# Fewer row buffers for the expert gathers in the last quarter of layer 0

## The edit

The index `i` counts the 1,024 gathers of layer 0 in the order of their issue. From position 748, which is tick 380, to the list's end of layer 0, a gather may take only buffers 0 to 10. Layer 1 has all 16 again. What is gathered, and in which order, stays the same.

```diff
         for i, gather in enumerate(gathers[0] + gathers[1]):
             kind, e = gather
             tick = 10000 if i >= 500 else i if i < V_LATER else (i + V_LATER) // 2
-            r = min((r for r in range(ROWS) if tick >= ROW_FREE_AT[r]), key=lambda r: (held_by[r][0], r))
+            few = 2 * 380 - V_LATER <= i < len(gathers[0])
+            r = min((r for r in range(11 if few else ROWS) if tick >= ROW_FREE_AT[r]), key=lambda r: (held_by[r][0], r))
             row_of[gather], row_before[gather], row_count[gather] = r, held_by[r][1], held_by[r][2] + 1
             held_by[r] = (i, gather, held_by[r][2] + 1)
```

## The program it belongs to

```python
def block(hb):                       # 128 tokens
    ...
    g = jax.nn.softmax(best, axis=-1)
    u = expert_u[expert]             # 128 tokens x 8 heads x 16 rows of 1024 f32
    v = expert_v[expert]
    a = jax.nn.gelu(jnp.einsum('td,thkd->thk', hb, u), approximate=False)
    return jnp.einsum('thk,thkd->td', (g * a), v)
```

## The kernel as it stood

| what | value |
|---|---|
| time, median of 3 runs | 2647.77 us (2644.21 to 2649.18) |
| the profiled execution | 2648.68 us, span 2646.5 us |
| PE, DVE, POOL, ACT busy | 85%, 62%, 60%, 25% of the span |
| gathers of `peer_u`, `peer_v` | 768 each, median 11.7 us from issue to landing |
| 1300 to 1400 us | POOL 70 issues, 411 GB/s |
| 1400 to 1500 us | POOL 69 issues, 389 GB/s |
| 1500 to 1600 us | POOL 78 issues, 409 GB/s |
| 1600 to 1700 us | POOL 78 issues, 409 GB/s |

### One profiled run, no edit

The page is one execution under the profiler, slowest core; times in us unless marked ns, Lnnn a source line. Parts: engine busy times, 40 slices in busy tenths (PEclk is TensorE's granted clock), DMA queues, the critical chain, the costliest instruction groups (busy, mean ns, idle before and its releaser), DMA issues.

```text
span 2646.5 us, 24219 instructions
## 1 busy us (share of the span) xinstructions
PE 2239.3 (85%) x6987; PEld 1137.4 (43%) x6987; DVE 1640.6 (62%) x3973; ACT 654.2 (25%) x1694; POOL 1584.9 (60%) x1556
## 2 busy tenths in 40 slices
PE   7798699999998888988878987879948888877777
PEld 3577355555453433443323532244734434322222
DVE  3845866677767666656657665427576666666653
ACT  2241323344412212211113121124212121222111
POOL 0001576677777766777766777600057777767775
PEclk8899799999999999999999999989979999999999
DMA  6634799999999999999999999933479999999997
GB/s 245 223 144 155 255 411 401 377 388 384 364 411 410 410 410 407 401 410 409 410 410 378 409 409 409 408 134 136 150 256 403 409 410 410 410 409 407 405 406 305
DMA packets 240787, 932.80 MB, mean 352 GB/s; under 512 B 27407, under 2 KB 27791, under 8 KB 226575
## 3 DMA queue, kind: packets, MB, share of 16 engines
q0 software_dynamic: 222320, 810.30, 77.8%
q1 hardware_dynamic: 18336, 120.96, 11.8%
HBM read 930.07 MB, written 1.08 MB: 352 GB/s over the span
## 4 chain that ended last, share of the span: by engine, by line
PE 37%; DMA 28%; POOL 20%; issue 8%; DVE 4%; ACT 1%; DVEq 1%; ACTq 0%; SPq 0%; POOLq 0%
DMA arena<-in_peer_v,weights 24%; POOL arena L579 20%; PE ps_o L791 18%; DMA arena<-in_peer_u,weights 3%; PE w L812 3%; PE w L1606 2%; PE w L1585 1%; PE w L1594 1%; PE ps_o L1674 1%; PE w L1813 1%; PE w L1558 1%; PE w L765 1%; DVEq L1897 1%; DVE arena L1856 1%; PE ps_s L828 1%
## 5 line engine op out<-in xcount | busy, mean ns | idle before, releaser
L791 PE MATMUL ps_o<-arena,weights 128*128 128x512 f32 x3072 | 1504.4, 618 | 294.7 <-DMA arena<-in_peer_v,weights 242.9
L1056 DVE CUSTOM_DVE_ANT_0 arena<-arena,h 128x1024 f32<-128x1024 f32 x768 | 940.2, 1226 | 673.5 <-DMA arena<-in_peer_u,weights 665.5
L579 POOL DMA_INDIRECT arena<-in_peer_u,weights x768 | 789.8, 1028 | 412.9 <-issue 218.1
L791 PEld LDWEIGHTS ps_o<-arena,weights 128*128 128x128 f32 x3072 | 551.3, 193 | 1038.7 <-DMA arena<-in_peer_v,weights 537.2
L579 POOL DMA_INDIRECT arena<-in_peer_v,weights x768 | 788.1, 1026 | 298.7 <-issue 148.3
L615 ACT ACTIVATE weights<-ident,weights 128x128 f32<-128x128 f32 x768 | 244.2, 390 | 811.9 <-DVE weights L1064 728.7
L812 PEld LDWEIGHTS w<-hT,weights 128*128 128x128 f32 x768 | 134.7, 192 | 90.9 <-issue 83.3
L812 PE MATMUL w<-hT,weights 128*128 128x256 f32 (+1 forms) x768 | 173.6, 349 | 0.0
L607 ACT ACTIVATE weights<-weights 128x8 f32<-128x8 f32 x96 | 20.0, 208 | 573.3 <-DVE weights L1056 573.1
L557 POOL DMA_DIRECT2D mod<-in_keysT x2 | 1.1, 546 | 216.3 <-DVE h L1921 216.3
L607 ACT ACT_TABLE_LOAD x55 | 70.6, 1283 | 1.0
(11 more groups left out here) (225 smaller groups left out, 1878.8 us busy)
## 6 DMA issues: line engine op xcount, KB each, us to landing
weights<-in_peer_w_query SPq DMA_DIRECT2D x27, 1024.0 KB, 8.1
weights<-in_mod_rows_w SPq DMA_DIRECT2D x12, 1024.0 KB, 5.1
arena<-in_peer_u,weights POOLq DMA_INDIRECT x768, 11.7
arena<-in_peer_v,weights POOLq DMA_INDIRECT x768, 11.7
mod<-in_mod_strips_w SPq DMA_DIRECT2D x12, 1024.0 KB, 8.0
weights<-in_mod_last_w SPq DMA_DIRECT2D x12, 1024.0 KB, 4.9
weights<-in_even_w_in SPq DMA_DIRECT2D x10, 1024.0 KB, 5.0
weights<-in_mod_cols_w SPq DMA_DIRECT2D x8, 1024.0 KB, 12.7
```

The source lines that it names most:

```text
L579: pool.indirect_dma_start(rows[:, r, :], None, a["peer_u"] if kind == "u" else a["peer_v"], bass.IndirectOffsetOnAxis(ap=idx[:, s % IDX_BU ...
L791: mm = pe.matmul(ps_o[:, b * 512:(b + 1) * 512], diag[:, e % HALF, :], rows[:, r, b * 512:(b + 1) * 512], start=(e % 128 == 0), stop=(e % ...
L1056: dve.tensor_tensor_reduce(out=u, in0=u, in1=h[:, tile_of(s), :], scale=1.0, scalar=0.0, op0=ALU.mult, op1=ALU.add, accum_out=dots[:, half ...
```

## A guess before measuring

GpSimd's gathers, one per 1.28 us, waiting for TensorE's buffers, with memory at 409 to 411 GB/s: two losses of 6.4 us make 12.8, taken as 9 to 10, smooth stretch near zero, giving 2,657 us, range 2,648 to 2,669.

## Measured

Change in run time: +0.2%.

| kernel | median, us | ratio to the kernel before | profiled span, us |
|---|---|---|---|
| before, 11 runs | 2649.18 | | 2646.5 |
| 11 buffers from step 380 to the layer's end, 11 runs | 2653.89 | 1.002 (1.0011 to 1.003) | 2651.7 |

The kernel became slower by 0.2%, about 5 us, with the interval clear of no change. The same code of before gave 2647.77 us in its first 3 runs and 2649.18 us in 11, and single runs of it lie between 2644.11 and 2654.79 us: they scatter by more than the effect. The traces are therefore compared between landmarks inside one execution.

What follows compares the result with a forecast made beforehand.

Steps and rivals of the forecast that it cites:

- within 0.2%: Case for the whole kernel: its time stays within 0.2% of the kernel before; chance 0.25.
- slower: Case for the whole kernel: it becomes slower than the kernel before; chance 0.72, forecast 2,657 us.
- two losses: Near 1,438 and at 1,535 us, where TensorE lags: 6.4 us each, 12.8 us for both.
- a guess that no row supports: Some of the loss near 1,438 us is hidden by that at 1,535 us: 9 to 10 of 12.8 us remain.
- The first lag: Near 1,438 us, behind the tile's end: the released buffer admits a gather five places earlier, costing 5 x 1.28 = 6.4 us.
- The second lag: At 1,535 us, behind strip and down-projection products: the released buffer admits a gather five places earlier, costing 6.4 us.
- The smooth stretch: Undisturbed gathers, around 1550 us: a buffer free at 1563.85 us just fits a gather at 1564.19; loss 0 to 3 us.
- The way to no slowdown: If the 11.7 us to landing is mostly queueing, fewer rows only shorten the queue, the memory path stays full: 2,648 us.
- That GpSimd can't win a stop back: Where TensorE lags, GpSimd shows no pace above one gather per 1.28 us to win back five places.

## Looking back

### Why the direction was right and the size was not

The prediction was 2,657 us, 9 us above the 2647.77 us of the first runs; measured were 2653.89 us against 2649.18 us, a ratio of 1.002 (1.0011 to 1.003), some 5 us. That lies on the border between the prediction's two main cases, within 0.2% (0.25) and slower (0.72). The 9 us were 12.8 us for two losses, cut to 9 or 10 by a guess that no row supports; the one loss that was real is about half of it.

**The main cause of the slowdown** is that 11 buffers no longer cover one wait, at the end of layer 0's third tile near 1,415 us. TensorE stands 5.12 us until VectorE has read the tile's sum (6.18 us in the kernel before, where it is harmless), and meanwhile no v buffer comes free. With 11 buffers GpSimd stops five gathers sooner in its list than with 16 (at the u row of tick 402, not the v row of tick 404), and resumes at the same moment (1418.02 against 1417.98 us). The memory path falls to 74 GB/s for 5 us where it had 306 GB/s, and the rows for the dot products come 4.3 us late at tick 404 and 5.5 us late at the layer's end. With 11 buffers in steps 380 to 416 alone the layer was 4.9 us longer, with 11 buffers only from step 416 on it was 0.5 us shorter (time ratio 0.9999), and with 11 buffers throughout but the sum read two ticks sooner, which cut TensorE's wait to 0.41 us, it was 1.0 us longer (time ratio 1.0006). Sooner reading with all 16 buffers gave nothing (ratio 1.0001), so this is no gain of its own. The lengths of the layer are of one trace each.

**The first lag.** For the third tile's end the prediction said that TensorE gives a buffer back late, that this buffer now admits a gather five places earlier in the list, and that GpSimd can't catch up: 5 gathers x 1.28 us = 6.4 us. The mechanism was right; it measured 4.9 to 5.6 us. The place was not quite: it read the hand-over from TensorE to GpSimd near 1,438 us, while the stop that costs ends at 1418 us, with VectorE's late reading of the sum as its cause, which the prediction does not name.

**The second lag, the step that failed.** The prediction priced the wait of GpSimd for TensorE behind the strip and down-projection products, near 1,535 us, at 6.4 us as well, since the chain of waits goes from TensorE to GpSimd there. It cost nothing: the dot products were 5.8 us late at tick 420, ahead of it, and 5.5 us at the layer's end. Through that stretch GpSimd fell back by a further 4.5 us (its u gathers from 5.7 us late at tick 428 to 10.2 us late at tick 440), and from 1500 us on the rows landed a median 7.9 us after issue where they had taken 11.7. In its sum the prediction took the time from issue to landing as fixed. It was a queue: at one pace of 2.56 us per tick it read 14.3, 11.7, 7.9 or 6.6 us, by how many buffers were free and when. A gather that is admitted later cost nothing here as long as the queue did not run empty, and the memory path kept 409 to 411 GB/s from 1475 to 1550 us. From 1478 to 1541 us the chain of waits holds TensorE alone. That the chain of waits runs from TensorE through GpSimd's unbroken issues there was read as a price; the runs show that it had none.

**The smooth stretch**, from about 1,550 us on, where nothing disturbs the gathers. Near zero was forecast, since a buffer would be wanted again after 11 x 1.28 = 14.1 us and was free after 13.7 us. Zero was measured, but not for that reason. In the changed kernel a row whose gather was issued at 1586.83 us was used from 1594.79 us and its buffer was free at 1596.77 us, and the gather 11 places behind started at 1600.93 us: 4.2 us to spare, since the queue had shortened.

**The way to no slowdown** that the prediction named, that the 11.7 us are mostly queueing and the memory path stays full, was true from step 416 on, some 110 of the 144 ticks that the change covers. It failed only at the tile's end, where the path did not stay full.

**That GpSimd can't win a stop back** held. Its quickest issues are 0.94 us with 0.30 us between them, 1.24 us against a steady 1.28 us. The kernel that had all 16 buffers again from step 416 kept its 4.9 us. Nor had the memory path pace to spare: behind the dip it moved 409 to 410 GB/s there, as in the kernel before.

### What to carry to other kernels

How deep a prefetch had to be was set here by the longest stop of the engine that gives buffers back, not by the steady pace: in the last quarter of layer 0, 11 of 16 buffers sufficed everywhere but at the tile's end. A median time from issue to landing may be the queue one has filled; before a wait of the issuing engine is priced, look whether the rate of the memory path drops behind it. Moving the reading of an accumulator ahead by two steps was worth nearly as much as five buffers of 512 KB, 4.5 of 5.5 us, but only where the buffers were short.

### What the runs showed of the hardware

A dip in the transfer rate can be free. Around the third tile's end the kernel before moves, over 40 us, 318 and 396 GB/s in two slices of 20 us; against 410 that is (92 + 14) x 20 / 410 = 5.2 us of traffic not moved. The kernel that reads the sum sooner moves 405 and 408 GB/s there, and ends its layer at the same time (684.59 against 684.49 us from the second reading).

The trace records sixteen completions for each gather, and these tell why. For the gathers that landed from 1405 to 1415 us in the kernel before, the first and the last completion lay a median 8.9 us apart, and the last came 6.6 us behind the mean of the sixteen; from 1430 to 1450 us these were 2.1 and 1.3 us. So most of the sixteen transfer engines had run well ahead of the slowest, and in the dip they lost this lead. Only the last completion makes a row usable, and the last completions never paused: in the kernel before they came at 1424.76, 1426.01, 1427.25 and 1428.51 us, although the gather that landed at 1427.25 us was issued only at 1417.98 us, behind GpSimd's stop of 8.96 us. In the changed kernel five in a row, from 1422.29 to 1430.93 us, came 1.99 to 2.41 us apart.

The six kernels give one account. Traffic not moved is against 410 GB/s in the 40 us from 360 us behind the second reading; the lead is the last completion behind the mean of the sixteen, a median over the gathers that landed 357 to 367 us and 382 to 402 us behind that reading (in the kernel before 1405 to 1415 us and 1430 to 1450 us):

| kernel | GB/s in the two slices | not moved, us | lead, us | not moved less lost lead, us | layer longer, us |
|---|---|---|---|---|---|
| before | 318, 396 | 5.2 | 6.6 to 1.3 | -0.1 | 0 |
| full change | 226, 365 | 11.2 | 6.0 to 0.9 | 6.1 | 5.5 |
| 11 buffers in steps 380 to 416 | 261, 388 | 8.3 | 4.2 to 1.0 | 5.1 | 4.9 |
| 11 buffers from step 416 | 349, 388 | 4.0 | 5.2 to 0.7 | -0.5 | -0.5 |
| sum read sooner, 16 buffers | 405, 408 | 0.3 | 6.3 to 6.1 | 0.1 | 0.1 |
| sum read sooner, 11 buffers | 311, 394 | 5.6 | 5.4 to 1.2 | 1.4 | 1.0 |

A dip costs what is left of it once the lead is used up, within 0.6 us in all six. That the leading engines ran empty is inferred from these completions, not seen engine by engine, and which engine is the slow one, and why, they do not say.

The Trainium skill, "DMA: Bandwidth & Descriptors", section "Why a DMA increments its semaphore by 16 and not by 1", says that a transfer runs on up to sixteen engines which finish independently, and that only the full sixteen means that the data has landed. The 8.9 us between first and last completion agree with it.
